# Order of the engines' work in a step of the HGRN2 recurrence: the next unit's gate moved to the head of ScalarE's step, the exponentials' buffers exchanged

**Trace summary.** The page is one execution under the profiler, slowest core; times in us unless marked ns, Lnnn a source line. Parts: engine busy times, 40 slices in busy tenths (PEclk is TensorE's granted clock), DMA queues, the critical chain, the costliest instruction groups (busy, mean ns, idle before and its releaser), DMA issues.

```text
span 684.7 us, 11873 instructions; the slowest of 8 cores (681.4 to 684.7 us)
## 1 busy us (share of the span) xinstructions
PE 513.1 (75%) x3488; PEld 242.2 (35%) x3488; DVE 490.5 (72%) x856; ACT 395.6 (58%) x643; POOL 191.9 (28%) x142
## 2 busy tenths in 40 slices
PE   0598769889887856788888886477787886887791
PEld 0143334444444332344444443233333332333230
DVE  1133029999999895687777787678788899889572
ACT  1000446676756525667776776678867766775432
POOL 6000001221222140012233223012104464447477
PEclk9999879999999869999999999688899999899896
DMA  9999973130315581000000004600301212121333
GB/s 171 186 152 243 249 133 109 56 101 9 109 55 98 106 122 30 1 2 1 2 0 2 1 1 90 97 2 1 124 1 43 82 61 94 65 90 63 123 123 123
DMA packets 32414, 53.42 MB, mean 78 GB/s; under 512 B 1632, under 2 KB 26336, under 8 KB 32224
## 3 DMA queue, kind: packets, MB, share of 16 engines
q0 software_dynamic: 19808, 17.83, 18.4%
q1 hardware_dynamic: 12544, 34.84, 15.4%
HBM read 56.86 MB, written 8.39 MB: 95 GB/s over the span
## 4 chain that ended last, share of the span: by engine, by line
DVE 29%; ACT 24%; issue 17%; PE 15%; DMA 7%; POOL 2%; SPq 2%; DVEq 1%; ACTq 1%; POOLq 0%
PE pr L210 8%; DMA xt<-xT 5%; ACT y L599 4%; DVE y L752 4%; ACT x L603 3%; ACT sig L601 3%; ACT x L597 3%; PE ps L210 3%; DVE rb L700 3%; DVE p L692 3%; SPq L991 2%; DMA vx<-vt 2%; DVE y L754 2%; DVE p L686 2%; ACT x L559 2%
## 5 line engine op out<-in xcount | busy, mean ns | idle before, releaser
L210 PE MATMUL ps<-xt,w 128*128 128x512 bf16 x576 | 150.8, 409 | 0.2 <-ACT x L597 0.2
L210 PE MATMUL pr<-w,xt 128*128 128x512 bf16 x352 | 84.0, 391 | 29.1 <-DMA w<-w_in 24.5
L210 PE MATMUL pr<-xt,w 128*128 128x512 bf16 x384 | 95.1, 395 | 4.3 <-DMA w<-w_in 4.3
L210 PEld LDWEIGHTS ps<-xt,w 128*128 128x128 bf16 x576 | 55.0, 103 | 63.5 <-issue 16.2
L916 POOL TENSOR_TENSOR rb<-tg,rb 128x512 f32<-128x512 f32 x16 | 29.6, 1849 | 158.7 <-DVE rb L700 158.7
L955 POOL TENSOR_TENSOR s<-yr,cm 128x384 bf16<-128x384 f32 x32 | 26.4, 826 | 169.8 <-DVE yr L797 169.8
L524 ACT ACTIVATE px<-ps 128x928 f32<-128x928 f32 (+1 forms) x48 | 46.2, 962 | 39.8 <-PE ps L266 32.9
L494 ACT ACTIVATE kx<-pr,cst 128x512 bf16<-128x512 f32 (+1 forms) x48 | 26.5, 614 | 69.6 <-PE pr L231 58.9
L210 PEld LDWEIGHTS pr<-w,xt 128*128 128x128 bf16 x352 | 34.9, 100 | 73.4 <-issue 36.5
L700 DVE RECIPROCAL rb<-pv 128x256 f32<-128x256 f32 x32 | 55.8, 1747 | 0.0
L970 POOL TENSOR_TENSOR lnb<-lnb,lnp 128x1024 f32<-128x1024 f32 x16 | 40.9, 2554 | 49.2 <-ACT lnb L630 49.2
(11 more groups left out here) (109 smaller groups left out, 1020.1 us busy)
## 6 DMA issues: line engine op xcount, KB each, us to landing
stg<-tab SPq DMA_DIRECT2D x12, 896.0 KB, 4.6
w<-w_in POOLq DMA_DIRECT2D x8, 1024.0 KB, 25.2
lnb<-xN SPq DMA_DIRECT2D x16, 512.0 KB, 3.5
out<-lnb SPq DMA_DIRECT2D x16, 512.0 KB, 2.8
vx<-vt SPq DMA_DIRECT2D x32, 160.0 KB, 12.0
xt<-xT POOLq DMA_DIRECT2D x4, 1024.0 KB, 36.2
xt<-xT POOLq DMA_DIRECT2D x4, 512.0 KB, 63.7
w<-w_out POOLq DMA_DIRECT2D x2, 1024.0 KB, 15.6
```

Of the source, the lines that this page charges most:

```text
L210: ins = e.matmul(out, lhsT=lhs(k), rhs=rhs(k), start=(k == 0), stop=(k == 7))
```

**Starting point.**

| | before |
|---|---|
| median of 3 runs | 686.36 us (685.8 to 699.32) |
| profiled execution, its own time | 686.27 us |
| its span (slowest core) | 684.7 us |
| spans of the eight cores | 681.4 to 684.7 us, granted clock 0.92 to 0.93 |
| busy: PE, DVE, ACT, POOL | 513.1 (75%), 490.5 (72%), 395.6 (58%), 191.9 us (28%) |
| forward steps with outputs, 289 to 412 us | 7.7 us each |
| backward steps with outputs, 446 to 506 us | 9.9 us each, granted clock 0.84 |
| the same with the output projection, 506 to 627 us | 13.3 us each |
| VectorE in a forward step | KE 0.69, QE 0.74, mask 0.68 us |
| TensorE's projection of eight matmuls, clock 1.0 | 1.89 us |

**Computes.**

```python
def step(S, inp):
    qc, kc, vc, gc = inp                 # gc = log f, f = lb + (1 - lb) * sigmoid(z), kc = 1 - f
    b = jnp.cumsum(gc, axis=2)
    b_last = b[:, :, -1:, :]
    o_inter = jnp.einsum('bhtd,bhde->bhte', qc * jnp.exp(b), S)
    diff = jnp.where(causal[:, :, None], b[:, :, :, None, :] - b[:, :, None, :, :], -jnp.inf)
    a = jnp.einsum('bhtd,bhtsd,bhsd->bhts', qc, jnp.exp(diff), kc)
    o_intra = jnp.einsum('bhts,bhse->bhte', a, vc)
    S = jnp.exp(b_last[:, :, 0, :, None]) * S + jnp.einsum('bhsd,bhse->bhde', kc * jnp.exp(b_last - b), vc)
    return S, o_inter + o_intra
...
o_h = (o_fwd + o_bwd).transpose(0, 2, 1, 3)
o_h = o_h * lax.rsqrt(jnp.mean(jnp.square(o_h), axis=-1, keepdims=True) + RMS_EPS)
o_h = o_h.reshape(B, T, D_HG) * hg_norm_gain.astype(jnp.float32)
o_h = o_h.astype(x.dtype) * jax.nn.silu(g_h)
y = jnp.einsum('bte,ed->btd', jnp.concatenate([o_a, o_h], axis=-1), w_out) + b_out
```

**Modification.** The gate of unit n+2 comes first in ScalarE's step, ahead of KET and of the exponentials of unit n+1. Its intermediate logarithm goes into X in place of Y1, so Y1 holds only the scan's result; the exponentials of that result are exchanged, so the one for the keys goes to X and comes first, and the one for the queries goes to Y1 in place. On VectorE the masked copy (AT) and the output's sum come ahead of the scan, the scan comes ahead of KE and QE, and the residual of the layer norm's first half ahead of the output's gate. On TensorE the step begins with zblk, kvmat comes behind the projections, and y half 0 ahead of ssmat.

```diff
--- before.py
+++ after.py
@@ -444,27 +444,28 @@
             for n in range(-2, 45):
                 z, o, k = n + 2, n - 1, n - 29
                 here = 0 <= n < 40
-                if 0 <= o < 40 and unit(o)[3]:
-                    omat(o)
-                if here:
-                    tmat(n)
                 if z < 40:
                     zblk(z)
                 if here:
-                    kvmat(n)
-                if z < 20 and unit(z)[3]:
-                    qhblk(z)
+                    tmat(n)
                 if n < 0:
                     vblk(2 * n + 4)
                     vblk(2 * n + 5)
                 if here and n < 20:
                     vblk(4 + n)
+                if 0 <= o < 40 and unit(o)[3]:
+                    omat(o)
+                if z < 20 and unit(z)[3]:
+                    qhblk(z)
                 if here and n >= 20 and unit(n)[3]:
                     ghblk(n)
+                if here:
+                    kvmat(n)
+                if 0 <= k < 16:
+                    yhalf(k, 0)
                 if 20 <= o < 40 and unit(o)[3]:
                     ssmat(o)
                 if 0 <= k < 16:
-                    yhalf(k, 0)
                     yhalf(k, 1)
 
 
@@ -552,28 +553,47 @@
             for n in range(-2, 47):
                 z, u, o, k = n + 2, n + 1, n - 1, n - 30
                 here = 0 <= n < 40
+                if z < 40:
+                    d, g, h, local = unit(z)
+                    e.wait_ge(S["pz"], z + 1)
+                    if z >= 2:
+                        e.wait_ge(S["vke"], z - 1)
+                    e.activation(out=X[z % 2][:, 1:513], in_=BZ, func=AF.Exp, scale=-1.0, bias=dc(D_NZ + 4 * d + h)).then_inc(S["ae"], 1)
+                    e.wait_ge(S["ae"], z + 1)
+                    e.activation(out=X[z % 2][:, 1:513], in_=X[z % 2][:, 1:513], func=AF.Ln, bias=dc(D_ONE)).then_inc(S["al1"], 1)
+                    e.wait_ge(S["al1"], z + 1)
+                    e.activation(out=SIG[z % 2][:, :], in_=X[z % 2][:, 1:513], func=AF.Exp, scale=-1.0).then_inc(S["asg"], 1)
+                    e.wait_ge(S["asg"], z + 1)
+                    e.activation(out=X[z % 2][:, 1:513], in_=SIG[z % 2][:, :], func=AF.Ln, scale=dc(D_OML + 4 * d + h),
+                                 bias=dc(D_LB + 4 * d + h)).then_inc(S["alf"], 1)
+                if here:
+                    e.wait_ge(S["pT"], n + 1)
+                    if n >= 2:
+                        e.wait_ge(S["pKV"], n - 1)
+                    e.activation(out=KET[n % 2][:, :], in_=BT, func=AF.Identity).then_inc(S["aket"], 1)
                 if 0 <= u < 40:
                     d, g, h, local = unit(u)
                     e.wait_ge(S["vsu"], u + 1)
+                    e.activation(out=X[u % 2][:, 1:513], in_=Y1[u % 2][:, :], func=AF.Exp, scale=-1.0 if d == 0 else 1.0).then_inc(S["akx"], 1)
                     if local:
-                        e.activation(out=X[u % 2][:, 1:513], in_=Y1[u % 2][:, :], func=AF.Exp, scale=1.0 if d == 0 else -1.0).then_inc(S["aqx"], 1)
-                        e.wait_ge(S["aqx"], loc(u))
-                    e.activation(out=Y1[u % 2][:, :], in_=Y1[u % 2][:, :], func=AF.Exp, scale=-1.0 if d == 0 else 1.0).then_inc(S["akx"], 1)
+                        e.wait_ge(S["akx"], u + 1)
+                        e.activation(out=Y1[u % 2][:, :], in_=Y1[u % 2][:, :], func=AF.Exp, scale=1.0 if d == 0 else -1.0).then_inc(S["aqx"], 1)
                     e.wait_ge(S["vps"], u + 1)
                     if u >= 2:
                         e.wait_ge(S["vst"], 4 * (u - 1))
                         if loc(u - 2) > 0:
                             e.wait_ge(S["gs"], 2 * loc(u - 2))
                     e.activation(out=CM[u % 2][:, :], in_=PSM[u % 2][:, :], func=AF.Exp).then_inc(S["acm"], 1)
-                if here:
-                    e.wait_ge(S["pT"], n + 1)
-                    if n >= 2:
-                        e.wait_ge(S["pKV"], n - 1)
-                    e.activation(out=KET[n % 2][:, :], in_=BT, func=AF.Identity).then_inc(S["aket"], 1)
                 if 0 <= o < 20 and unit(o)[3]:
                     _, g, h, _ = unit(o)
                     e.wait_ge(S["pO"], loc(o))
                     e.activation(out=OF[:, g - 1, h, :], in_=BO, func=AF.Identity).then_inc(S["aof"], 1)
+                if z < 20 and unit(z)[3]:
+                    _, g, h, _ = unit(z)
+                    e.wait_ge(S["pq"], loc(z))
+                    if z == 4:
+                        e.wait_ge(S["gpr"], 16)
+                    e.activation(out=QS[:, g - 1, h, :], in_=BQ, func=AF.Identity, bias=cc(C_QH + h)).then_inc(S["aqv"], 1)
                 if 20 <= o < 40 and unit(o)[3]:
                     x = loc(o) - 16
                     e.wait_ge(S["vo"], x)
@@ -582,32 +602,6 @@
                     else:
                         e.wait_ge(S["pO"], 16)
                     e.activation(out=RS[:, :], in_=O32[o % 2][:, :], func=AF.Square).then_inc(S["asq"], 1)
-                if 0 <= k < 16:
-                    e.wait_ge(S["vag"], k + 1)
-                    e.activation(out=MV[k % 2][:, 14:15], in_=MV[k % 2][:, 13:14], func=AF.Ln, bias=dc(D_LE)).then_inc(S["alnv"], 1)
-                    e.wait_ge(S["alnv"], k + 1)
-                    e.activation(out=MV[k % 2][:, 14:15], in_=MV[k % 2][:, 14:15], func=AF.Exp, scale=-0.5).then_inc(S["arsv"], 1)
-                if z < 40:
-                    d, g, h, local = unit(z)
-                    e.wait_ge(S["pz"], z + 1)
-                    if z >= 2:
-                        e.wait_ge(S["vke"], z - 1)
-                        if loc(z - 2) > 0:
-                            e.wait_ge(S["vqe"], loc(z - 2))
-                    e.activation(out=X[z % 2][:, 1:513], in_=BZ, func=AF.Exp, scale=-1.0, bias=dc(D_NZ + 4 * d + h)).then_inc(S["ae"], 1)
-                    e.wait_ge(S["ae"], z + 1)
-                    e.activation(out=Y1[z % 2][:, :], in_=X[z % 2][:, 1:513], func=AF.Ln, bias=dc(D_ONE)).then_inc(S["al1"], 1)
-                    e.wait_ge(S["al1"], z + 1)
-                    e.activation(out=SIG[z % 2][:, :], in_=Y1[z % 2][:, :], func=AF.Exp, scale=-1.0).then_inc(S["asg"], 1)
-                    e.wait_ge(S["asg"], z + 1)
-                    e.activation(out=X[z % 2][:, 1:513], in_=SIG[z % 2][:, :], func=AF.Ln, scale=dc(D_OML + 4 * d + h),
-                                 bias=dc(D_LB + 4 * d + h)).then_inc(S["alf"], 1)
-                if z < 20 and unit(z)[3]:
-                    _, g, h, _ = unit(z)
-                    e.wait_ge(S["pq"], loc(z))
-                    if z == 4:
-                        e.wait_ge(S["gpr"], 16)
-                    e.activation(out=QS[:, g - 1, h, :], in_=BQ, func=AF.Identity, bias=cc(C_QH + h)).then_inc(S["aqv"], 1)
                 if here and n >= 20 and unit(n)[3]:
                     _, g, h, _ = unit(n)
                     x = loc(n) - 16
@@ -619,6 +613,11 @@
                     e.activation(out=GE[n % 2][:, :], in_=GE[n % 2][:, :], func=AF.Ln, bias=dc(D_ONE)).then_inc(S["agl"], 1)
                     e.wait_ge(S["agl"], x)
                     e.activation(out=GE[n % 2][:, :], in_=GE[n % 2][:, :], func=AF.Exp, scale=-1.0).then_inc(S["ags"], 1)
+                if 0 <= k < 16:
+                    e.wait_ge(S["vag"], k + 1)
+                    e.activation(out=MV[k % 2][:, 14:15], in_=MV[k % 2][:, 13:14], func=AF.Ln, bias=dc(D_LE)).then_inc(S["alnv"], 1)
+                    e.wait_ge(S["alnv"], k + 1)
+                    e.activation(out=MV[k % 2][:, 14:15], in_=MV[k % 2][:, 14:15], func=AF.Exp, scale=-0.5).then_inc(S["arsv"], 1)
                 if 20 <= o < 40 and unit(o)[3]:
                     x = loc(o) - 16
                     e.wait_ge(S["pSS"], x)
@@ -799,6 +798,8 @@
             for n in range(-2, 47):
                 z, u, o, k = n + 2, n + 1, n - 1, n - 29
                 here = 0 <= n < 40
+                if 0 <= n <= 20:
+                    vevac(3 + n)
                 if 1 <= k < 17:
                     kk = k - 1
                     e.wait_ge(S["pY1"], kk + 1)
@@ -808,33 +809,8 @@
                     e.bn_stats(out=MV[kk % 2][:, 6:12], in_=LNB[kk % 4][:, 512:1024]).then_inc(S["vb1"], 1)
                     e.wait_ge(S["vb1"], kk + 1)
                     e.bn_aggr(out=MV[kk % 2][:, 12:14], in_=MV[kk % 2][:, 0:12]).then_inc(S["vag"], 1)
-                if 0 <= n <= 20:
-                    vevac(3 + n)
-                bo = 20 <= o < 40 and unit(o)[3]
-                if bo:
-                    _, g, h, _ = unit(o)
-                    x = loc(o) - 16
-                    e.wait_ge(S["pO"], loc(o))
-                    if x > 2:
-                        e.wait_ge(S["voh"], x - 2)
-                    e.tensor_tensor(out=O32[o % 2][:, :], in0=BO, in1=OF[:, g - 1, h, :], op=ALU.add).then_inc(S["vo"], 1)
-                if 0 <= u < 40:
-                    d, g, h, local = unit(u)
-                    e.wait_ge(S["akx"], u + 1)
-                    if u >= 2:
```

(69 more changed lines are left out.)

**Effect.** Run time went up by 4.5%.

| | before | changed |
|---|---|---|
| runs compared | 683.7 to 686.4 us | 715.94 and 716.19 us |
| ratio, with 95% interval | | 1.0447 (1.0415 to 1.048) |
| span of the slowest core in the profile | 684.7 us | 714.4 us |
| busy: PE, DVE, ACT, POOL | 513.1, 490.5, 395.6, 191.9 us | 528.2, 495.9, 396.6, 176.6 us |

The median of all four runs of the changed kernel, 726.18 us, holds two in which the cores of one die had a lower clock, so the text goes by 716.1 us.

What follows compares the result with a forecast made beforehand. The prediction took loops of waits to bound forward and early backward steps, and VectorE's work those with projection. It summed 686.4 + 1.5 - 1.5 - 3 - 2 + 1.5 to about 683 us, 667 to 693 in 8 of 10 cases.

Steps and rivals of the forecast that it cites:

- work stays, only stretched operations may shrink: Backward steps with the output projection: VectorE almost without waits at 13.3 us, some 0.3 us less in each of nine steps: 3 us.
- The halo units may give 1 or 2 us: Halo units: a possible gain of 1 or 2 us from the change.
- The two-step loop of the forward steps: Forward half: TensorE's order closes a loop of 15.5 us per two steps, 7.75 a step; no gain, perhaps 1 or 2 us lost.
- Backward steps without projection: Backward half without output projection: new loop from zblk to ssmat of 9.3 to 10 us, about 1 or 2 us gained in six steps.
- The last units lose 1 or 2 us: Last units: 1 or 2 us lost, as y half 0 precedes ssmat and the residual part precedes OH.
- The strongest other way: Forward half: loop through vblk and kvmat doesn't close, steps fall to 6.6 us, kernel 666 us; faster by over 2% had 0.22.

**Why the prediction was wrong.**

The forecast was 683 us (667 to 693) with no real change; the measured time is 716.1 us. The main cause is two placements on VectorE. The first was left out of the forecast, and of the second the forecast counted 1 or 2 us in the last units alone. One is the reads of the value projections behind the scan in the first two steps: put back ahead of it, that alone brought 701.3 us, and done alone in the old kernel it made 696.1 of about 685. The other is the output's gate multiplication OH behind the layer norm's residual, where it runs into GpSimd's product: put back, that alone brought 700.4 us. With both, and with KET (ScalarE's copy of the transposed keys) ahead of the gate in four steps, the kernel took as long as before the change (ratio 0.9983).

- **The start wasn't in the sum.** The prediction went stage by stage through the steady steps and took none of the two steps that fill the pipeline, though the diff moves the scan ahead of the reads there. In TensorE's order the next unit's zblk (the projection that feeds its gate) stands behind two value projections into one bank, the second waits for the read of the first, and the read now waited for scan and gate. In the changed kernel's timeline TensorE is idle 6.08 us ahead of the second value projection, and gates come 13.1 and 13.7 us apart instead of 7.4 and 8.7. Undoing this saved 14.8 us.
- **In the steps with the output projection VectorE's "work stays, only stretched operations may shrink", 3 us gained.** That operations were stretched was seen (KE, the decayed keys, took 1.2 to 1.6 us instead of 0.69 in seven units), what stretched them wasn't asked. OH, with both operands in SBUF, becomes ready while GpSimd multiplies two SBUF tiles; it takes 2.58 us instead of 0.69 and ends 0.55 us after GpSimd; ten of the sixteen are stretched like this. KE had such a delay before the change and has lost it. Operations that read one operand from PSUM (the residual, 0.68 us) run beside GpSimd unhindered. The Trainium skill, page "SBUF — State Buffer", section "Who interferes with whom", says that a VectorE instruction with two SBUF inputs contends with a GpSimd instruction that reads SBUF, and that the order of issue decides which of the two blocks. The traces agree: OH took 0.69 us when it started 0.25 us ahead of GpSimd's product, which then took 2.67 us, and 2.82 us when it started 0.08 us behind it, with the product at 2.35 us. With OH ahead of the residual the step fell from 14.0 to 12.4 us, below the old kernel's 13.3: the new order does bring about 14 us over these units (180.1 us before, 166.0 with that edit), and the stall ate them (179.2 us).
- **"The halo units may give 1 or 2 us."** The sign was wrong. With the gate first on ScalarE, KET comes behind it, kvmat (the matmuls that read KET) behind KET, and the next zblk behind kvmat: 7.8 to 8.9 us a step instead of 6.5 to 7.2, 5.6 us between the ends of forward and halo. The operations of this loop weren't followed in the forecast. KET put first again in four steps saved 2.8 us in all, but only 0.9 us of it in the halo; the steps stayed at 7.7 to 7.9 us, since KET then waits for the scan's keys and holds up the gate. So the chain of waits shows what holds these steps, and no run has made them short again.
- **The two-step loop of the forward steps, 7.75 us and no gain: right in kind and, at full clock, in size** (8.1 and 7.6 us in turn, 7.85 a step). The loop runs from zblk through gate, scan, KE and QE, the state, the value projection and kvmat to the zblk two steps on. What failed is the clock behind it. The sum took every projection at 1.9 us, as in the old kernel's stage with a granted clock of 1.00. In the changed kernel the granted clock was 0.91 on the slowest core from 290 to 363 us. Three value projections there, ahead of which TensorE had been idle for 1.7 to 1.85 us, took 3.25 to 3.54 us, near to wholly at the 1.2 GHz level, and a pair of steps took 17.3 to 17.8 us. From the first KET to that of unit 18 the forward half took 143.8 us, 7.5 us more than the 136.2 before. On the fastest core of the same execution, at a granted clock of 0.98, it took 138.8 us, so about 2.5 us come without the low clock and the other 5 with it. With the start mended the low clock came later and the half still took 146.2 us, so on the slowest core the forward steps pay about 8 to 10 us to the new order. By the Trainium skill, page "TensorE: Matmul & The Clock Gate", section "What's actually happening", the clock follows how busy TensorE has been of late; the trace agrees in that the block that took 3.57 us came after 6.08 us of idling, and 1.89 us in the old kernel after 1.42 us. The wait just ahead doesn't settle it alone: after 1.72 us a block took 3.45 us on the slowest core (at 307.75 us) and 1.89 us on the fastest (at 303.77 us).
- **Backward steps without projection, 9.3 to 10 us** forecast: 10.4 us on the slowest core and 8.8 us in some steps on the fastest, against 9.9 before. The loop was right, its clock again the open term.
- **The last units lose 1 or 2 us**: from KET 39 to the end 54.3 us before and 56.4 after, in size as forecast. The forecast named the residual ahead of OH as one reason, but as an order and not as a collision; two of the OHs there took 2.75 and 2.79 us, and with OH put back the stretch took 55.5 us.
- **The strongest other way** was put as forward steps at 6.6 us and 666 us in all. The way that came about, slower by over 2%, had a chance of 0.07. No work was added, as the forecast said, but that isn't a reason for nothing getting slower in a kernel with five engines of fixed order, where what is moved up moves all behind it down.

What stays open: the forward half's two-step loop is read from the chain; making the value projection last in TensorE's step didn't shorten it (723.0 us, 8.0 us a step), as the chain then went through GpSimd's scaled copy of the state (S) and the output's matmuls. Which order would let the early gate bring its gain there wasn't tried. Nor was the share of the low clock in the forward half's loss measured by an edit of its own; the 2.5 and 5 us above compare two cores of one execution, in which the waits differ too.

**What to carry to other kernels.**

When the order of a software pipeline is turned, walk the filling steps and the thin steps (halo, last units) with the new order as well as the full ones: list for each moved operation what now stands ahead of it and who waits for it, and follow the ring till it closes, over two steps if need be. An operation whose duration in the trace is two or three times that of its twins marks a collision; before moving it or its neighbours, see which operation of the other engine overlaps it, and put operations with two SBUF operands where GpSimd is idle. A loop that one edit opens is replaced by the next longest, so the gain of an edit is the distance between the two and not the length of what was removed.

**What the runs showed of the hardware.**

- VectorE's OH, a product of two SBUF tiles of 128x512, took 0.69 us when it started ahead of GpSimd's product of 128x1024 or apart from it, and 2.5 to 2.8 us when the product had begun. GpSimd pays as well: its product took 2.84 us when it started 0.1 us after a VectorE operation on SBUF tiles (o, L879), 2.67 us when it started 0.25 us after OH, and 2.36 us when it started as OH ended.
- A projection of eight matmuls took 1.89 us with the granted clock of its stage at 1.00, and up to 3.4 to 3.6 us in stages of 0.71 to 0.91. From 324 to 345 us in the changed kernel only the two blocks that followed a wait of 1.85 us were slow (3.25 and 3.54 us), and the five between them ran at 1.89 us.
- Cores with the same program and the same orders ended 12 us apart (702.1 and 714.4 us), the later with the lower granted clock (0.923 and 0.909). With the start mended the eight spans lay within 7 us.
